# The second feed-forward's down product: seven products for eight in 14 of its 44 steps, and the residual kept in HBM

## The chip, the cores and the metric

The kernel runs on one core of a Trainium2 chip, as one program on its five engines: TensorE (PE, matrix products into the eight banks of PSUM), ScalarE (ACT) and VectorE (DVE, elementwise), GpSimd (POOL), and SyncE (SP), which issues most of the transfers. The metric is the device time of one execution in microseconds (us), the median of three runs. The profile is one execution, and its span runs from the first to the last instruction of the program.

## The reference

A decoder block over 256 tokens and 16 meta tokens that are put ahead of them, 2048 wide, in float32: a half-step SwiGLU feed-forward, a mixing block with two short convolutions, and a second half-step feed-forward. Then a norm, and the meta tokens are dropped:

```python
def swiglu(h, w_gate, w_up, w_down):
    return (jax.nn.silu(h @ w_gate) * (h @ w_up)) @ w_down

hs = hs + FFN_RES_SCALE * swiglu(rmsnorm(hs, ffn1_norm[l]), ffn1_w_gate[l], ffn1_w_up[l], ffn1_w_down[l])
hs = hs + token_mixing(rmsnorm(hs, mix_norm[l]), w_in[l], ...)
hs = hs + FFN_RES_SCALE * swiglu(rmsnorm(hs, ffn2_norm[l]), ffn2_w_gate[l], ffn2_w_up[l], ffn2_w_down[l])
out = rmsnorm(hs, final_norm)
return out[:, N_META:]
```

The change lies in the third line: the product of the second feed-forward's activations (256 x 5632) with `ffn2_w_down` (5632 x 2048), and in what is added to it and how it is normed.

## The kernel before

All weights stream from HBM in blocks of 128 x 1024 float32 (512 KB). Precision is kept by splitting every operand into two parts of a shorter type, a high part and a low rest: a product of two tiles is three matmuls, high x high, low x high, high x low. A weight block goes through four engines. SP loads it into one of four buffers `raw` (`load`, L394, waits until the low part of four blocks before is made). ScalarE makes the high part (`high`, L733, the instruction is L739; it waits for the load and until TensorE has used the block four before, `block_used`). VectorE makes the low part (`low`, L973, the instruction is L977). TensorE multiplies (it waits for `lo_ready`). High and low parts have four buffers each, so three blocks can lie ready ahead of TensorE.

The stages follow each other: gu1 and down1 (first feed-forward), ag, cv, b, out_sc, out_cf (mixing), gu2 (gate and up of the second feed-forward: 22 groups of 8 blocks) and down2 (the down product). In gu2 a group gives two tiles of 128 channels by 256 tokens: `finish` takes them from PSUM, applies Silu, multiplies, and splits the result into `a_both` (steps 0 to 2, two to four blocks into the next group). On ScalarE and VectorE the groups of gu2 run in a loop of two groups each.

In down2 the tokens are on the partitions of the result: the activations are loaded into TensorE as weights, 128 channels by 128 tokens, and 512 columns of `ffn2_w_down` stream through. `last_group` (L649) does four groups of 512 columns, each of 22 blocks, a block being 2 tiles of 128 rows of the weights by 512 columns: per block 2 row tiles x 2 token halves x 3 matmuls = 12, into two banks. After each group VectorE adds half of it to the residual (L1126), ScalarE sums the squares (`token_squares`, L756), and VectorE multiplies by the norm's gain (`token_gain`, L1132).

The residual `res` has the channels on the partitions, so it must be turned: VectorE transposes squares of 32 x 32 in place during gu2 (`turn_residual`, L1303, and L1297), and ScalarE's queue issues 32 transfers that put the squares in place, from SBUF to SBUF in pieces of 32 elements, two after each of the blocks 4 to 19 of down2 (`move_residual`, L766). The last 512 columns of the second token half are not moved: TensorE adds them by four transposing products (L681).

At the end the last group's last four blocks are taken for one token half first, so that its norm can run while TensorE does the other half. The tail is the loop at L1333 on VectorE and L952 on ScalarE, and six transfers of the output (L453, L456, L966).

## Time and profile before

| | us |
|---|---|
| median of three runs | 1846.93 (1845.04 to 1865.7) |
| the profiled execution | 1847.86 |
| its span | 1846.1 |
| TensorE busy | 1836.4 (99%) |
| VectorE busy | 1094.0 (59%) |
| ScalarE busy | 899.6 (49%) |
| read from HBM, written to it | 339.02 MB, 2.10 MB |

A matmul's row gives the time from its start to its modelled end, and matmuls overlap: what one costs is the distance between the starts of two. The chain of waits goes back from the last instruction to what released each; its shares say which engine the time hung on. For a transfer the profile gives the time from its issue to its landing. down2 runs from 1598.2 us to 1838.5, and the tail behind it to 1846.1.

### The profile page before, as it was taken

The page shows a single profiled execution, that of the slowest core. Times are in us where ns is not written, and L with a number is a line of the kernel's source. Part 1 is how long each engine was busy: PE and PEld are TensorE (multiplying, and loading weights), DVE is VectorE, ACT ScalarE, POOL GpSimd, SP SyncE. Part 2 cuts the span into 40 slices and gives each one's busy share as a digit, 9 for nine tenths or more (in the row PEclk, how much of TensorE's full clock was granted, in tenths as well). Part 3 has the DMA queues.
Part 4 walks back from the last instruction along what each step waited for, and adds up shares of the span by engine and source line. Part 5 has one row for each costly group of instructions (what it writes and reads, how often), then busy time and mean ns, then how long its engine had stood idle before and what let it go on. Part 6 is the DMA issues. An engine that isn't in the chain of part 4 may idle for free.

```text
span 1846.1 us, 34859 instructions
## 1 busy us (share of the span) xinstructions
PE 1836.4 (99%) x14389; PEld 1792.5 (97%) x14389; DVE 1094.0 (59%) x1235; ACT 899.6 (49%) x1146; POOL 5.8 (0%) x16
## 2 busy tenths in 40 slices
PE   9999999999999999999999999999999999999998
PEld 9999999999999999999999999999999999988886
DVE  7555555555554455469899888555555555544554
ACT  7444334344443444359888665444444444443443
POOL 1000000000000000000000000000000000000000
PEclk9999999999999999999999999999999999999999
DMA  7655555555567777755655566666666666786564
GB/s 231 193 176 179 173 181 174 178 178 175 181 173 180 176 178 179 179 175 173 189 183 176 179 206 184 198 192 193 192 192 193 193 193 193 220 228 195 194 194 138
DMA packets 298208, 344.13 MB, mean 186 GB/s; under 512 B 25487, under 2 KB 238833, under 8 KB 298000
## 3 DMA queue, kind: packets, MB, share of 16 engines
q1 hardware_dynamic: 282672, 340.44, 60.8%
q10 hardware_dynamic: 15168, 2.37, 0.8%
q8 instruction: 59, 0.97, 0.2%
q14 instruction: 21, 0.17, 0.0%
q0 software_dynamic: 288, 0.19, 0.0%
HBM read 339.02 MB, written 2.10 MB: 185 GB/s over the span
## 4 chain that ended last, share of the span: by engine, by line
PE 98%; ACT 1%; DVE 1%; DMA 0%; issue 0%; DVEq 0%; ACTq 0%
PE ps L533 28%; PE ps L531 28%; PE ps L532 28%; PE ps L665 4%; PE ps L667 4%; PE ps L666 4%; ACT tap_product L850 0%; DMA raw<-in_w_out 0%; PE ps L513 0%; PE ps L493 0%; DVE w_same__lo L977 0%; ACT w_same__hi L739 0%; ACT y_f L867 0%; DVE y_f L1098 0%; ACT o_tok L962 0%
## 5 line engine op out<-in xcount | busy, mean ns | idle before, releaser
L533 PE MATMUL ps<-x_hi,w_class__lo 128*128 128x272 f32 (+2 forms) x3200 | 901.8, 282 | 0.0
L531 PE MATMUL ps<-x_hi,w_class__hi 128*128 128x272 f32 (+2 forms) x3200 | 901.0, 282 | 0.1
L532 PE MATMUL ps<-x_lo,w_class__hi 128*128 128x272 f32 (+2 forms) x3200 | 900.4, 281 | 0.0
L977 DVE TENSOR_TENSOR w_class__lo<-raw,w_class__hi 128x1024 fp32r<-128x1024 f32 x400 | 489.3, 1224 | 417.8 <-ACT w_class__hi L739 416.3
L739 ACT ACTIVATE w_class__hi<-raw 128x1024 fp32r<-128x1024 f32 x400 | 424.2, 1061 | 564.5 <-PE ps L533 564.4
L532 PEld LDWEIGHTS ps<-x_lo,w_class__hi 128*128 128x128 f32 x3200 | 602.3, 188 | 0.0
L531 PEld LDWEIGHTS ps<-x_hi,w_class__hi 128*128 128x128 f32 x3200 | 601.5, 188 | 0.3 <-PE ps L547 0.3
L533 PEld LDWEIGHTS ps<-x_hi,w_class__lo 128*128 128x128 f32 x3200 | 601.7, 188 | 0.0
L977 DVE TENSOR_TENSOR w_same__lo<-raw,w_same__hi 128x1024 fp32r<-128x1024 f32 x200 | 244.2, 1224 | 253.8 <-ACT w_same__hi L739 253.6
L739 ACT ACTIVATE w_same__hi<-raw 128x1024 fp32r<-128x1024 f32 x200 | 211.6, 1060 | 315.9 <-PE ps L533 171.6
L533 PE MATMUL ps<-a_hi,w_same__lo 128*128 128x272 f32 x640 | 183.4, 287 | 0.0
L531 PE MATMUL ps<-a_hi,w_same__hi 128*128 128x272 f32 x640 | 183.4, 287 | 0.0
L532 PE MATMUL ps<-a_lo,w_same__hi 128*128 128x272 f32 x640 | 183.3, 286 | 0.0
L665 PE MATMUL ps<-w_same__hi,a_both 128*128 128x512 f32 x352 | 137.0, 389 | 0.0
L667 PE MATMUL ps<-w_same__lo,a_both 128*128 128x512 f32 x352 | 136.9, 389 | 0.0
L666 PE MATMUL ps<-w_same__hi,a_both 128*128 128x512 f32 x352 | 136.9, 389 | 0.0
L532 PEld LDWEIGHTS ps<-a_lo,w_same__hi 128*128 128x128 f32 x640 | 120.6, 188 | 0.0
L531 PEld LDWEIGHTS ps<-a_hi,w_same__hi 128*128 128x128 f32 x640 | 120.5, 188 | 0.0
L533 PEld LDWEIGHTS ps<-a_hi,w_same__lo 128*128 128x128 f32 x640 | 120.5, 188 | 0.0
L850 ACT ACTIVATE tap_product<-z,par 128x256 f32<-128x256 f32 x232 | 98.7, 494 | 0.0
L667 PEld LDWEIGHTS ps<-w_same__lo,a_both 128*128 128x128 f32 x352 | 66.1, 188 | 13.9
L666 PEld LDWEIGHTS ps<-w_same__hi,a_both 128*128 128x128 f32 x352 | 66.1, 188 | 13.7
(178 smaller groups left out, 1506.6 us busy)
## 6 DMA issues: line engine op xcount, KB each, us to landing
raw<-in_ffn_w_up SPq DMA_DIRECT2D x176, 512.0 KB, 3.5
raw<-in_ffn_w_down SPq DMA_DIRECT2D x176, 512.0 KB, 5.0
raw<-in_ffn_w_gate SPq DMA_DIRECT2D x175, 512.0 KB, 3.5
raw<-in_w_in SPq DMA_DIRECT2D x80, 512.0 KB, 3.7
raw<-in_w_out SPq DMA_DIRECT2D x32, 512.0 KB, 4.7
x_tok<-in_x SPq DMA_DIRECT2D x4, 512.0 KB, 8.6
gain_tok<-in_final_norm SPq DMA_DIRECT2D x1, 1024.0 KB, 4.7
o_tok<-res ACTq DMA_DIRECT2D x16, 64.0 KB, 5.9
```

The costliest lines, as they stand in the source:

```text
L531: pe.matmul(dst, w_high, act_high, start=first, stop=False)
L532: pe.matmul(dst, w_high, act_low, start=False, stop=False)
L533: return pe.matmul(dst, w_low, act_high, start=False, stop=last)
L665: pe.matmul(dst, a_hi[:, k, toks], w_high, start=k == 0, stop=False)
L666: pe.matmul(dst, a_lo[:, k, toks], w_high, start=False, stop=False)
L667: m = pe.matmul(dst, a_hi[:, k, toks], w_low, start=False, stop=k == KF - 1)
L739: act.activation(block_weights(phase, g, i)[0], raw_rows(phase, s), ACT.Copy).then_inc(hi_ready, 1)
L850: act.activation(tap_product[:, q % PRODUCTS, c % 2, :], z[:, c, 2 + n:2 + n + SEQ], ACT.Copy, scale=cf_tap(2 + n, c)).then_inc(cf_product, 1)
L977: dve.tensor_tensor(w_lo, raw_rows(phase, s), w_hi.bitcast(F32), ALU.subtract).then_inc(lo_ready, 1)
```

## The change

down2 now has two groups of 1024 columns, each of 22 steps. A step is two blocks: the same two row tiles (k0, k1) for the left and for the right 512 columns, each a block of its own. A step of eight products (`eight_products`) is 24 matmuls, those of before in another order, into four banks ("outcomes": token half x column half). In the steps 2, 5, 8, 11, 13, 15 and 17 of each group (`SEVEN`) the 2 x 2 products of tiles are made by Strassen's scheme in Winograd's form: seven products, 21 matmuls. It takes sums of tiles as operands. Of the activations they are made once in gu2, for seven of its 22 groups (`combine_tokens`: four operations of 128 x 128 on VectorE, a split of 128 x 384 on ScalarE and VectorE). Of the weights they are made in each such step: `combine_weights` (four operations of 128 x 512 on VectorE, each waiting for the one before; the second changes the right block's raw buffer in place, so that ScalarE's high part of that block waits for it, `diff_first`), `diff_hi` (128 x 1536 on ScalarE) and `low_difference` (128 x 1536 on VectorE). There is one buffer for them, so the next `combine_weights` waits for `diff_used`, the end of the step of seven before. Four of the products gather in four more banks, the others go into the outcomes' banks; after step 17, `add_parts` adds the four into the output tile by eight operations on VectorE.

The residual is turned whole in gu2, and goes from there in 32 transfers of 64 KB, in pieces of 32 elements, to HBM: into `out`, where the result will lie (`move_residual`, now two after each of the blocks 0 to 15 of gu2's groups 2 and 3). In the first half of down2 it comes back in eight transfers of 256 KB (`place_residual`, one after each of the blocks 8 to 15). That frees `res` for the sums of activations. The transposing products are gone. The gain comes in four pieces, after the blocks 22 to 25 of down2. On ScalarE and VectorE gu2's groups stand one after another in the program, without a loop.

In the tail the last two steps take the first token half first, then the second half's left, then its right columns. The first addition of a product to the residual, its squares and its scaling follow in that order.

The core of the diff:

```diff
+    G_LAST = G_D // 2
...
+    SEVEN = (2, 5, 8, 11, 13, 15, 17)
+    N_SEVEN = len(SEVEN)
...
+             ("gu2", G_FF, N_GU), ("down2", G_LAST, 2 * N_DOWN)]
     block0, group0, n_groups, n_blocks = {}, {}, {}, {}
...
             n = n_groups[phase]
+            if phase == "gu2":
+                for g in range(n):
+                    body(g, g % 2)
+                return
...
+                    start_block("down2", g, 2 * i)
+                    if g == 0:
+                        pe.wait_ge(alo_ready["gu2"], i + 1)
+                        pe.wait_ge(more_low, n + 1)
+                    w_high, w_low = block_weights("down2", g, 2 * i)
+                    three(product_bank(g, 0), act(0, first), w_high[:, 0, :], w_low[:, 0, :], once, last)
+                    three(outcome_bank(g, 0, 0), act(1, first), w_high[:, 1, :], w_low[:, 1, :],
+                          False, False).then_inc(block_used, 1)
+                    start_block("down2", g, 2 * i + 1)
+                    w_high, w_low = block_weights("down2", g, 2 * i + 1)
+                    three(product_bank(g, 1), act(0, second), w_high[:, 0, :], w_low[:, 0, :], once, last)
+                    three(outcome_bank(g, 0, 1), more(2), w_high[:, 1, :], w_low[:, 1, :],
+                          False, False).then_inc(block_used, 1)
+                    pe.wait_ge(diff_low, N_SEVEN * g + n + 1)
+                    three(product_bank(g, 3), more(0), diff_hi[:, 0, :], diff_lo[:, 0, :], once, last)
+                    three(product_bank(g, 2), more(1), diff_hi[:, 1, :], diff_lo[:, 1, :], once, last)
+                    three(outcome_bank(g, 1, 0), act(1, second), diff_hi[:, 2, :], diff_lo[:, 2, :],
+                          False, False).then_inc(diff_used, 1)
...
+                    if i in SEVEN:
+                        seven_products(i)
+                    else:
+                        eight_products(i)
...
-                    for h in range(HALVES):
+                            start_block("down2", g, 2 * i + c)
+                            m = half_block(i, c, 0)
+                    m.then_inc(tile_done, 1)
+                    for c in range(2):
                         for i in range(split, N_DOWN):
-                            if h == 0:
-                                start_block("down2", g, i)
-                            m = half_block(i, h)
+                            m = half_block(i, c, 1)
                         m.then_inc(tile_done, 1)
...
+                    act.wait_ge(res_turned, TURNS)
+                for n in (2 * (b - begin), 2 * (b - begin) + 1) if begin <= b < begin + SQUARES * SQUARES * HALVES // 2 else ():
+                    q, s = n % SQUARES, n // SQUARES
+                    toks = slice(s * SQUARE, (s + 1) * SQUARE)
+                    placed = out[0, toks, :].rearrange("p (t q j) -> p t q j", q=SQUARES, j=SQUARE)
+                    act.dma_start(placed[:, :, q, :], res[q * SQUARE:(q + 1) * SQUARE, :, META + toks.start:META + toks.stop]
+                                  ).then_inc(res_moved, 16)
...
+            def place_residual(b):
...
-                    act.dma_start(placed[:, :, q, :], turned).then_inc(res_moved, 16)
+                    act.wait_ge(res_moved, 16 * HALVES * SQUARES ** 2)
+                if first <= b < first + 2 * SET:
+                    h, cols = (b - first) // G_D, out_pieces[(b - first) % G_D]
+                    act.dma_start(o_tok[:, h, cols], out[0, h * P:(h + 1) * P, cols]).then_inc(res_placed, 16)
...
+            def down_twice():
+                for g in range(G_LAST):
+                    for b in range(2 * N_DOWN):
+                        i, c = divmod(b, 2)
+                        if i in SEVEN and c == 1:
+                            act.wait_ge(diff_first, N_SEVEN * g + SEVEN.index(i) + 1)
+                        high("down2", g, b)
+                        if i in SEVEN and c == 1:
+                            n = N_SEVEN * g + SEVEN.index(i)
+                            act.wait_ge(diff_set, 3 * n + 3)
+                            act.activation(diff_hi[:, :, :], diff_sum[:, :, :], ACT.Copy).then_inc(diff_high, 1)
+                        if g == 0:
...
+                        if b == 2 * SEVEN[-1] + 3:
+                            act.wait_ge(diff_used, N_SEVEN * (g + 1))
+                            act.activation(partial[:, 0, :], ps[:, product_bank(g, 0), :], ACT.Copy).then_inc(first_copied, 1)
...
+            def combine_tokens(g):
+                n = SEVEN.index(g)
+                k0, k1 = t2[:, 0, 0:P], t2[:, 1, 0:P]
+                k0_second, k1_second = t2[:, 0, P:SEQ], t2[:, 1, P:SEQ]
+                sums = more_sums[n][:, :, :]
+                dve.wait_ge(pair_product, n + 1)
+                if n >= 2:
+                    dve.wait_ge(res_moved, 16 * HALVES * SQUARES ** 2)
+                dve.tensor_tensor(sums[:, 0, :], k0, k0_second, ALU.subtract).then_inc(more_sum, 1)
+                dve.wait_ge(more_sum, 3 * n + 1)
+                dve.tensor_tensor(k0_second, k0_second, k1_second, ALU.add).then_inc(prod_ready["gu2"], 1)
+                dve.wait_ge(prod_ready["gu2"], g + 1)
+                dve.tensor_tensor(sums[:, 1, :], k0_second, k0, ALU.subtract).then_inc(more_sum, 1)
+                dve.wait_ge(more_sum, 3 * n + 2)
+                dve.tensor_tensor(sums[:, 2, :], k1, sums[:, 1, :], ALU.subtract).then_inc(more_sum, 1)
...
+            def combine_weights(g, i):
...
+                n = N_SEVEN * g + SEVEN.index(i)
+                sides = [slot("down2", g, 2 * i + c) for c in range(2)]
+                for c in range(2):
+                    dve.wait_ge(raw_loaded[sides[c]], 16 * turn("down2", g, 2 * i + c) + (16 if sides[c] else 0))
+                left, right = (raw_rows("down2", s) for s in sides)
...
+                dve.tensor_tensor(sums[:, 0, :], right[:, 1, :], right[:, 0, :], ALU.subtract).then_inc(diff_set, 1)
+                dve.wait_ge(diff_set, 3 * n + 1)
+                dve.tensor_tensor(right[:, 0, :], right[:, 0, :], left[:, 0, :], ALU.subtract).then_inc(diff_first, 1)
+                dve.wait_ge(diff_first, n + 1)
+                dve.tensor_tensor(sums[:, 1, :], right[:, 1, :], right[:, 0, :], ALU.subtract).then_inc(diff_set, 1)
+                dve.wait_ge(diff_set, 3 * n + 2)
+                dve.tensor_tensor(sums[:, 2, :], left[:, 1, :], sums[:, 1, :], ALU.subtract).then_inc(diff_set, 1)
...
+            def low_difference(g, i):
+                dve.wait_ge(diff_high, N_SEVEN * g + SEVEN.index(i) + 1)
+                dve.tensor_tensor(diff_lo[:, :, :], diff_sum[:, :, :], diff_hi[:, :, :].bitcast(F32),
+                                  ALU.subtract).then_inc(diff_low, 1)
...
+            def down_twice():
+                after = SEVEN[-1] + 2
+                for g in range(G_LAST):
+                    for b in range(2 * N_DOWN):
+                        i, c = divmod(b, 2)
+                        if i in SEVEN and c == 0:
...
+                        if g == 0 and b in (2, 3, 4):
+                            finish("gu2", G_FF - 1, b - 2)
+                        if g == 1 and b == 1:
+                            dve.wait_ge(block_used, before_block("down2", 1, 0))
+                            dve.wait_ge(part_added, PARTS)
+                            for h in range(HALVES):
+                                for side in range(2):
+                                    add_outcome(0, h, side)
+                        if g == 1 and b in (2 * SEVEN[0] + 2, 2 * SEVEN[0] + 3):
...
+            dve.wait_ge(part_added, 2 * PARTS)
+            dve.wait_ge(tile_done, 1)
+            add_outcome(1, 0, 0)
+            add_outcome(1, 0, 1)
+            last_norm(0)
+            dve.wait_ge(tile_done, 2)
+            add_outcome(1, 1, 0)
+            scale_last(0, 2)
+            scale_last(0, 3)
+            dve.wait_ge(tile_done, 3)
+            add_outcome(1, 1, 1)
+            last_norm(1)
+            scale_last(1, 2)
+            scale_last(1, 3)
```

The program's order shows what TensorE, VectorE and the tail make of it.

TensorE in down2 before, at the border of two blocks of the first group (`w_same__hi` and `w_same__lo` are the split weight block, the number is its buffer; `a_both` are the split activations):

```order
L665 MATMUL ps<-w_same__hi_95,a_both 128x512
L666 MATMUL ps<-w_same__hi_95,a_both 128x512
L667 MATMUL ps<-w_same__lo_99,a_both 128x512
L665 MATMUL ps<-w_same__hi_96,a_both 128x512 [waits alo_ready_gu2,lo_ready]
L666 MATMUL ps<-w_same__hi_96,a_both 128x512
L667 MATMUL ps<-w_same__lo_100,a_both 128x512
```

TensorE now, in the first step of seven, from the start of its right block (`more_hi`, `more_lo` are split sums of activations, `diff_hi`, `diff_lo` split sums of weights):

```order
L703 MATMUL ps<-w_same__hi_96,a_both 128x512 [waits lo_ready]
L704 MATMUL ps<-w_same__hi_96,a_both 128x512
L705 MATMUL ps<-w_same__lo_100,a_both 128x512
L703 MATMUL ps<-w_same__hi_96,more_hi_184 128x512
L704 MATMUL ps<-w_same__hi_96,more_lo_191 128x512
L705 MATMUL ps<-w_same__lo_100,more_hi_184 128x512
L703 MATMUL ps<-diff_hi,more_hi_184 128x512 [waits diff_low]
L704 MATMUL ps<-diff_hi,more_lo_191 128x512
L705 MATMUL ps<-diff_lo,more_hi_184 128x512
```

A block was 12 matmuls and is now 6 in a step of seven; 9 more follow that read sums of weights, and the first of these waits for `diff_low`.

VectorE in down2 before, at the end of the first group (the additions take the group's two halves from PSUM):

```order
L977 TENSOR_TENSOR w_same__lo_99<-raw,w_same__hi_95 128x1024 [waits hi_ready]
L1126 SCALAR_TENSOR_TENSOR o_tok<-ps,o_tok 128x512 [waits res_moved,block_used]
L1126 SCALAR_TENSOR_TENSOR o_tok<-ps,o_tok 128x512 [waits res_moved]
L977 TENSOR_TENSOR w_same__lo_100<-raw,w_same__hi_96 128x1024 [waits hi_ready]
L977 TENSOR_TENSOR w_same__lo_101<-raw,w_same__hi_97 128x1024 [waits hi_ready]
```

VectorE now, around the last step of seven of the second group (`raw` is the loaded block):

```order
L1110 TENSOR_TENSOR w_same__lo_99<-raw,w_same__hi_95 128x1024 [waits hi_ready]
L1110 TENSOR_TENSOR w_same__lo_100<-raw,w_same__hi_96 128x1024 [waits hi_ready]
L1291 TENSOR_TENSOR diff_sum<-raw 128x512 [waits diff_used,raw_loaded3,raw_loaded2]
L1293 TENSOR_TENSOR raw<-raw 128x512 [waits diff_set]
L1295 TENSOR_TENSOR diff_sum<-raw 128x512 [waits diff_first]
L1297 TENSOR_TENSOR diff_sum<-raw,diff_sum 128x512 [waits diff_set]
L1110 TENSOR_TENSOR w_same__lo_101<-raw,w_same__hi_97 128x1024 [waits hi_ready]
L1110 TENSOR_TENSOR w_same__lo_102<-raw,w_same__hi_98 128x1024 [waits hi_ready]
L1302 TENSOR_TENSOR diff_lo<-diff_sum,diff_hi 128x1536 [waits diff_high]
```

Ahead of the two low parts of the step stand four operations that wait for both of its loads and for the end of the step of seven before, and behind them the low part of the sums.

VectorE's last rows before (`tok` holds the norm's numbers by token):

```order
L1363 TENSOR_SCALAR o_tok<-o_tok,tok 128x512 [waits gain_halved,tok_read,last_newton0]
L1363 TENSOR_SCALAR o_tok<-o_tok,tok 128x512 x2
L1366 SCALAR_TENSOR_TENSOR o_tok<-o_tok,tok,gain_tok 128x512
L1343 TENSOR_REDUCE tok<-tok_sums 128x1 [waits sums_set]
L1346 TENSOR_SCALAR tok<-tok 128x1 [waits sums_begun]
L1349 SCALAR_TENSOR_TENSOR tok<-tok_sums,tok 128x1 [waits sums_set,sums_begun]
L1352 RECIPROCAL tok<-tok 128x1 [waits last_sd]
L1354 SCALAR_TENSOR_TENSOR tok<-tok 128x1 [waits last_newton1]
L1356 TENSOR_SCALAR tok<-tok 128x1 [waits last_newton1]
L1358 TENSOR_TENSOR tok<-tok 128x1 [waits last_newton1]
L1363 TENSOR_SCALAR o_tok<-o_tok,tok 128x512 [waits gain_halved,tok_read,last_newton1]
L1366 SCALAR_TENSOR_TENSOR o_tok<-ps,tok,gain_tok 128x512
```

VectorE's last rows now:

```order
L1346 SCALAR_TENSOR_TENSOR o_tok<-ps,o_tok 128x512 [waits tile_done,last_newton0]
L1596 SCALAR_TENSOR_TENSOR o_tok<-o_tok,tok,gain_piece_207 128x512
L1596 SCALAR_TENSOR_TENSOR o_tok<-o_tok,tok,gain_piece_208 128x512
L1346 SCALAR_TENSOR_TENSOR o_tok<-ps,o_tok 128x512 [waits tile_done]
L1575 TENSOR_REDUCE tok<-tok_sums 128x1 [waits sums_set]
L1578 TENSOR_SCALAR tok<-tok 128x1 [waits sums_begun]
L1581 SCALAR_TENSOR_TENSOR tok<-tok_sums,tok 128x1 [waits sums_set,sums_begun]
L1584 RECIPROCAL tok<-tok 128x1 [waits last_sd]
L1586 SCALAR_TENSOR_TENSOR tok<-tok 128x1 [waits last_newton1]
L1588 TENSOR_SCALAR tok<-tok 128x1 [waits last_newton1]
L1590 TENSOR_TENSOR tok<-tok 128x1 [waits last_newton1]
L1596 SCALAR_TENSOR_TENSOR o_tok<-o_tok,tok,gain_piece_207 128x512 [waits last_newton1]
```

The addition that the second token half's right columns wait for now stands behind the scalings of the first half, and those behind the first half's norm.

## Rows read from the trace of the kernel before

**Rows 1.** The page: span, and the chain of waits by engine.
```profile
span 1846.1 us, 34859 instructions
...
PE 98%; ACT 1%; DVE 1%; DMA 0%; issue 0%; DVEq 0%; ACTq 0%
```
**Rows 2.** Busy time by stretch: a part of gu2, and down2's start.
```profile
core 0: us, PE busy (x) PEld busy (x) DVE busy (x) ACT busy (x) POOL busy (x), PEclk, DMA share, GB/s
1163.00:1207.00 44.00, 44.00 (x391) 44.00 (x390) 24.74 (x25) 19.48 (x21) 0.00 (x0) 1.00 0.61 192
...
1601.40:1647.40 46.00, 46.00 (x205) 38.09 (x204) 21.45 (x18) 18.30 (x19) 0.00 (x0) 1.00 1.05 261
```
**Rows 3.** Groups of down2 and the tail: count, busy us, mean ns, idle.
```profile
L665 PE MATMUL ps<-w_same__hi,a_both 128*128 128x512 f32 x352 | 137.0, 389 | 0.0
...
L977 DVE TENSOR_TENSOR w_same__lo<-raw,w_same__hi 128x1024 fp32r<-128x1024 f32 x85 | 104.2, 1226 | 116.6 <-ACT w_same__hi L739 116.6
L739 ACT ACTIVATE w_same__hi<-raw 128x1024 fp32r<-128x1024 f32 x85 | 90.1, 1060 | 137.3 <-PE ps L667 132.4 <-DMA raw<-in_ffn_w_down 3.3 <-PE ps L533 1.7
```
**Rows 4.** Waits in down2: us in total, times, longest.
```profile
ACT w_same__hi L739 <- PE ps L667: 132.4, 82, 2.6
```
**Rows 5.** Timeline of TensorE: the first and last of the last 60 matmuls.
```profile
1824.78 0.39 PE L665 MATMUL ps<-w_same__hi,a_both 128*128 128x512 f32 x1
...
1838.15 0.39 PE L667 MATMUL ps<-w_same__lo,a_both 128*128 128x512 f32 x1
```
**Rows 6.** Chain of waits in order of time, at the transposing products.
```profile
1810.41 0.89 PE ps L681 x8
```
**Rows 7.** Timeline of VectorE: two dependent operations, and four low parts in a row.
```profile
1039.96 0.68 DVE L1156 TENSOR_TENSOR zc<-zc,tap_product 128x512 f32<-128x512 f32 x1
1040.68 0.69 DVE L1160 TENSOR_TENSOR zc<-zc,zd 128x512 f32<-128x512 f32 x1
...
1079.81 4.62 DVE L977 TENSOR_TENSOR w_same__lo<-raw,w_same__hi 128x1024 fp32r<-128x1024 f32 x4
```
**Rows 8.** Loads issued one by one in down2, 1740 to 1795 us.
```profile
DMA to landing us min/median/max: 4.2/4.8/5.0
```
**Rows 9.** Six loads issued close together in out_cf, 1074.5 to 1085 us.
```profile
L398 SPq DMA_DIRECT2D raw<-in_w_out x6: 367/368/368, 1075.3 to 1084.5; - x6
...
DMA to landing us min/median/max: 4.1/5.5/6.2
```
**Rows 10.** Queues and issues, 1601 to 1648 us (q10 is ScalarE's queue).
```profile
q1 hardware_dynamic: 5221, 10.45, 74.2%
q10 hardware_dynamic: 14848, 1.84, 29.6%
...
raw<-in_ffn_w_down SPq DMA_DIRECT2D x18, 512.0 KB, 5.9
```
**Rows 11.** Loads of gu2, 1163 to 1207 us: KB, us to landing.
```profile
raw<-in_ffn_w_gate SPq DMA_DIRECT2D x9, 512.0 KB, 4.4
```
**Rows 12.** Timeline of VectorE in the tail.
```profile
1833.14 0.69 DVE L1340 SCALAR_TENSOR_TENSOR o_tok<-o_tok,ps 128x512 f32<-128x512 f32 x1 [3.06 <-PE ps L667]
...
1836.13 0.17 DVE L1352 RECIPROCAL tok<-tok 128x1 f32<-128x1 f32 x1 [1.29 <-ACT tok L957]
...
1836.97 1.28 DVE L1363 TENSOR_SCALAR o_tok<-o_tok,tok 128x512 f32<-128x512 f32 x3
...
1840.64 0.48 DVE L1363 TENSOR_SCALAR o_tok<-o_tok,tok 128x512 f32<-128x512 f32 x1
1841.04 0.74 DVE L1366 SCALAR_TENSOR_TENSOR o_tok<-ps,tok,gain_tok 128x512 f32<-128x512 f32 x1
```
**Rows 13.** Timeline of ScalarE in the tail.
```profile
1833.86 0.63 ACT L760 ACTIVATE sq_tok<-o_tok 128x512 f32<-128x512 f32 x1 [5.04 <-DVE o_tok L1340]
...
1834.60 1.28 ACT L957 ACT_TABLE_LOAD   x1
...
1838.58 0.60 ACT L763 ACTIVATE sq_tok<-ps 128x512 f32<-128x512 f32 x1 [2.48 <-PE ps L667]
```

## What the change will do to the time

> **What bounds the kernel now.** I read the page first: a span of 1846.1 us, and a chain of waits that is TensorE for 98% [rows 1]. TensorE is busy without a gap in each stage looked at, and its granted clock is 1.00, the higher of its two levels [rows 2]. So a second saved on TensorE is a second saved, as long as the engines that feed it keep ahead. Then the groups of the last stage: 3 x 352 = 1056 matmuls of 512 columns, 85 ScalarE splits of 1.06 us and 85 VectorE splits of 1.23 us [rows 3]. A matmul's own 389 ns overlaps its neighbours', so its price is the pitch: from the first to the last of 60 rows 13.37 us pass, 13.37 / 59 = 0.2266 us each [rows 5]. A weight block is 12 matmuls, 2.72 us. Third, the waits: ScalarE's split waits 82 times for TensorE to free a weight buffer [rows 4], so the feeders are ahead, and both have slack: VectorE 1.23 of 2.72 us.
>
> The profiled execution took 1847.86 us, 1.76 us more than its span, and 0.93 us more than the median of the three runs (1846.93). The sum goes against 1847.86.
>
> **What the change removes.** Of 44 steps (two weight blocks, 24 matmuls), 14 issue 21. The order shows it: 1056 matmuls of 512 columns become 1014. 42 x 0.2266 = 9.5 us. The eight transposing matmuls that added the last part of the residual go too: 0.9 us of the chain [rows 6]. Gross 10.4 us, 0.56% of the time, all of it on TensorE, in a stage where nothing else is the bound. This is also the most that can be won.
>
> **What it adds to VectorE.** For a step of seven: four dependent operations of 128x512 (L1291 to L1297 of the changed kernel) and one low part of 128x1536. Two dependent operations of that size start 0.72 us apart [rows 7], so 4 x 0.72 = 2.9 us. 1024 columns take 1.23 us [rows 3] and 512 take 0.69 [rows 7], 0.54 more per 512, so 1536 take about 1.8 us. With two ordinary splits (four in a row take 4.62 us, 1.15 each [rows 7]) VectorE has 7.0 us for a step on which TensorE spends 21 x 0.2266 = 4.8 us. It is paid by the neighbours. Where steps of seven stand two apart (11, 13, 15, 17), VectorE needs 2.9 + 1.8 + 4 x 1.15 = 9.3 us for the two steps and TensorE 45 x 0.2266 = 10.2. It fits, with 0.9 us over. ScalarE takes 1.06 us for 1024 columns and 0.63 for 512 [rows 3, 13], so about 1.5 for the 1536 of diff_hi, and 4 x 1.06 + 1.5 = 5.7 us: no bound.
>
> The sharper limit is a loop. combine_weights waits for both raw blocks of its step, and it stands ahead of the low parts that free raw buffers. From the issue of the second load: landing t, four operations 2.9, two low parts 2.35, four handovers of 0.04 (1838.54 to 1838.58 [rows 5, 13]), and the load for the step two later is issued. So t + 5.4 (2.9 + 2.35 + 0.15) must not exceed 10.2: t up to 4.8 us. Loads that go out singly land in 4.2 to 5.0, median 4.8 [rows 8]. But here they go out in pairs 1.2 us apart, and such a burst, six of the same size and row layout, landed in 4.1 to 6.2, median 5.5 [rows 9]. There are three such intervals in each half of the columns, six in all. The wait for diff_low stands after four of the seven products, and reckoned from diff_used it is due 24 + 12 = 36 matmuls, 8.2 us, later against 7.0 of work, so each half has about 1 us in hand. Loss = 6 x (t - 4.8) - 2: nothing at t = 5.0, 2.2 us at 5.5, 6.4 us at 6.2. I take t = 5.3, between the single loads and the burst's median, since here two go out together and not six: 1.0 us. Bounds 0 and 6.4.
>
> Three other waits are new; I cost them at nothing, with their cover. (a) At block 1 of the second half VectorE waits for the first half's last product, then adds four outcomes (4 x 0.69 = 2.8 us). Queued behind are the low part of block 2 (done 4.0 us after that product, due at 2 x 2.72 = 5.4) and the first combination: done by 2.8 + 2.35 + 2.9 + 2.35 + 1.8 = 12.2 us, due after 4 blocks and 12 products, 13.6. (b) ScalarE stands at diff_used after step 17 to copy one product (0.6 us); two split blocks, 5.4 us, lie ahead of TensorE. (c) In the gate/up stage seven groups get four operations of 128x128 and a low part of 128x384, below 2.5 us together, against 1.2 us idle in each block of 2.72 on VectorE (24.74 of 44.00 us busy over 16.2 blocks [rows 2]) and three blocks of weights ahead. If that cover is gone, each costs the difference, about 1 us.
>
> **The residual.** Before, 32 transfers in 128-byte pieces ran beside the first 16 blocks of the last stage, and DMA was full there (share 1.05, [rows 2]); the stage's loads still landed in 5.9 us and TensorE missed nothing [rows 2, 10]. These pieces took 29.6% of 47 us [rows 10], 13.9 us of all 16 engines for 1.84 MB; now it is 2.1 MB, 15.9 us. They go out on ScalarE's queue in groups 2 and 3 of the gate/up stage, over 16 blocks or 43.5 us, where loads fill 0.61 [rows 2]. At the same price 15.9 / 43.5 = 37%, together 98%: it fits as it did before. What no row shows is the price of 128-byte pieces written to HBM and not to SBUF. Bounds: 1x and, with no row near it, 4x. A load there lands in 4.4 us [rows 11] and is due four blocks less a split after its issue, 10.9 - 1.1 = 9.8: 5.4 us in hand. I take 1x, since the transfers of before moved pieces of the same size at the same pace, two a block, and keep 4x for the range. The page "DMA: Bandwidth & Descriptors" of the Trainium skill, section "Specifications", says that transfers of less than 512 B make a DMA engine read, modify and write, and its section "Why small descriptors are slow (HBM only)" that transfers between SBUF and SBUF are spared. No row here shows pieces written to HBM, so the trace neither agrees nor differs; by that rule this part of the change is a step backwards and the sum would be rival B's, by the row it costs nothing. Reading back is 2.1 MB in 2 KB rows over 8 blocks, lighter than what it replaces; the gain's 1 MB moves from the start of the stage to its 22nd block.
>
> **The tail.** TensorE ends at 1838.15 + 0.39 = 1838.54 [rows 5]; call it 0. Before, ScalarE squares PSUM directly at +0.04 and the root's steps are done at +2.10 (1840.64) [rows 12, 13]. After, the first row half is free 24 products earlier, at -5.4. VectorE: two additions of 0.69 to -4.0; ScalarE two squares of 0.74 to -3.2, table and root 1.53 (1834.60 to 1836.13) to -1.7; VectorE's steps 0.84 to -0.8 [rows 12, 13]. Only then, in its order, addition (1, first), two scalings of 0.74, and the last addition, done at +2.1 where its data came at 0. Square, root and steps take the 2.06 us they took before (1838.58 to 1840.64): +4.2, or +3.8 if operations overlap as back-to-back ones do; 1.7 to 2.1 late. The last two scalings are 0.74 each for 0.48 and 0.74 [rows 12]: 0.3 more. I take 2.2 us; bounds 1.5 and 3.
>
> **Sum.** 1847.86 - 9.5 - 0.9 + 2.2 + 1.0 = 1840.7 us; 0.93 off for the profiled execution against the median: about 1840.
>
> **Rivals.** Likeliest, 69%: as summed, 1836.5 (no stall, tail cheaper) to 1843.
> Rival A, 17%: the loop through loads and VectorE becomes the bound. For it: 9.3 of 10.2 us, and the burst's landing. Against: six loads there, two here. At t = 6.2 the loss is 6.4 in place of 1.0 and the time 1845.4; at 7.0, 11.2 and 1850.2. Range 1843 to 1853.
> Rival B, on the other side, 10%: 128-byte writes to HBM hold up the gate/up loads and ScalarE's queue. For it: no room at 98%. Against: 5.4 us in hand, and an equal load that was borne before [rows 2, 10]. At twice the price demand is 61 + 73 = 134% for 43.5 us, 14.8 us behind, less 5.4: 9.4 lost, 1849.4, slower than before. It decides from about 1.9x (7 us lost). At four times it would be 41 us lost, 1881. The rule of the Trainium skill named above speaks for this rival. I give 10% in all, most of it near 2x.
> The remaining 4%: better than 1836.5, if the last additions don't queue as I walked them.
> That the change does less than it says is excluded by the order: 42 matmuls and the eight transposes are gone.
>
> **The numbers.** Range 1836 to 1852: the likeliest case, most of A, a part of B; the likeliest one's own is 1836.5 to 1843. The measurement can tell about 2%, 37 us, from no change. A gain of 37 us is out of reach (10.4 at most): 0.5%. A loss of it needs B beyond four times or both rivals together: 1.5%. The rest, 98%, is within 2%.
>
> **What would show it.** In the changed profile: 1014 matmuls of 512 columns at a pitch of 0.227 us; no gap on TensorE in the gate/up stage (else B: its split blocks wait for DMA, the pieces' share far over 37% of groups 2 and 3); gaps in front of the fifth product of steps 13 to 17 in both halves (A), with VectorE over 9 tenths there and loads landing above 5.3; the end of the span 9.5 to 10 us behind TensorE's last product, 7.6 before. The prediction is wrong if the last stage, 240 us before, doesn't shrink to about 230.

## The result and the profile after

The changed kernel takes 1837.66 us (median of 20 runs, 1836.46 to 1857.3), the kernel before, run in alternation, 1846.26. The medians make 0.9953, half a per cent faster; the ratio of the comparison is 0.994, 95% interval 0.9915 to 0.9966, clearly more than the measurement's scatter. A few runs some 20 us above the rest (four of before, one now) are in this ratio, and a single one of 2609.0 us before is not; apart from these before took 1844.54 to 1848.13 us and the changed kernel 1836.46 to 1840.77, which don't overlap. The forecast was 1840.0 us, range 1836 to 1852, and 98% for a change within 2%.

The page of the changed kernel, span and chain of waits by engine, as in [rows 1]:

```profile
span 1834.7 us, 34582 instructions
...
PE 98%; DVE 1%; ACT 1%; issue 0%; DVEq 0%; ACTq 0%
```

TensorE still sets the end, so the stages can be measured on it. Timeline of TensorE, the first matmul of down2 in the kernel before, then the first and the last in the changed one:

```profile
1598.08 0.39 PE L665 MATMUL ps<-w_same__hi,a_both 128*128 128x512 f32 x1
```

```profile
1595.44 0.39 PE L703 MATMUL ps<-w_same__hi,a_both 128*128 128x512 f32 x1
...
1825.06 0.39 PE L705 MATMUL ps<-w_same__lo,a_both 128*128 128x512 f32 x1
```

From 1595.44 to 1825.06 + 0.39 down2 takes 230.0 us. Before it took 240.46 (from 1598.08 to the last one's end at 1838.54 [rows 5]). That is 10.4 us less: the 9.5 of the 42 matmuls and the 0.9 of the transposing ones, and nothing lost. From TensorE's end the span goes on for 9.3 us, 7.5 before: 1.8 us more. Net 8.6 us, the distance of the medians. (The two profiled spans lie 11.4 us apart; 2.6 of it is that down2 began earlier in this execution.)

Busy time by stretch (columns as in [rows 2]), and the queues of the first of them, as in [rows 10]:

```profile
1163.00:1207.00 44.00, 44.00 (x391) 44.00 (x390) 26.43 (x30) 19.92 (x22) 0.00 (x0) 1.00 0.90 233
1597.00:1820.00 223.00, 223.00 (x985) 184.65 (x985) 175.90 (x181) 111.88 (x110) 0.00 (x0) 1.00 0.64 207
```

```profile
q1 hardware_dynamic: 8579, 8.51, 64.6%
q10 hardware_dynamic: 13728, 1.71, 25.2%
```

While the residual goes out to HBM, TensorE runs 391 matmuls in 44 us as before, and DMA is at 0.90. The gate/up loads land in 4.8 to 4.9 us (median), 4.4 before [rows 11]. In down2 TensorE is busy for 223.00 of 223.00 us. VectorE's share there is 79%, 48% before (113.5 of 236 us). Waits in down2, as in [rows 4]:

```profile
ACT w_same__hi L831 <- PE ps L705: 49.5, 34, 3.7
ACT w_same__hi L831 <- DVE raw L1293: 28.8, 11, 3.8
DVE diff_sum L1291 <- DMA raw<-in_ffn_w_down: 20.4, 8, 4.2
```

ScalarE waited 82 times for TensorE, 132.4 us; now it is 34 times and 49.5 us. Two new waits stand beside it: ScalarE's high part of the right block for the second operation of the combination (L1293), and the combination for its loads. The feeders are close behind TensorE now, and the experiments ask how close.

### The profile page after: what moved, and what is told of

Read it like the earlier page. It is cut to its first block, busy times and chain, and to the rows that moved or that the text cites. A ratio compares the mean times of both kernels' runs of the same rounds, so it can differ in the third digit from the quotient of the medians.

```text
span 1834.7 us, 34582 instructions
## 1 busy us (share of the span) xinstructions
PE 1823.3 (99%) x14339; PEld 1781.4 (97%) x14339; DVE 1169.2 (64%) x1351; ACT 924.7 (50%) x1171; POOL 5.5 (0%) x15
## 4 chain that ended last, share of the span: by engine, by line
PE 98%; DVE 1%; ACT 1%; issue 0%; DVEq 0%; ACTq 0%
PE ps L577 28%; PE ps L579 28%; PE ps L578 28%; PE ps L704 4%; PE ps L703 4%; PE ps L705 4%; ACT tap_product L975 0%; PE ps L559 0%; PE ps L539 0%; DVE o_tok L1596 0%; DVE o_tok L1346 0%; DVE y_f L1239 0%; ACT sq_tok L854 0%; PE ps L608 0%; DVE y_f L1234 0%
## 5 line engine op out<-in xcount | busy, mean ns | idle before, releaser
L704 PE MATMUL ps<-w_same__hi,a_both 128*128 128x512 f32 x282 | 109.7, 389 | 0.0
L703 PE MATMUL ps<-w_same__hi,a_both 128*128 128x512 f32 x282 | 109.7, 389 | 0.0
L705 PE MATMUL ps<-w_same__lo,a_both 128*128 128x512 f32 x282 | 109.7, 389 | 0.0
L577 PE MATMUL ps<-y_both,w_same__hi 128*128 128x256 f32 x256 | 71.2, 278 | 0.4 <-DVE w_same__lo L1110 0.2
L578 PE MATMUL ps<-y_both,w_same__hi 128*128 128x256 f32 x256 | 70.7, 276 | 0.0
```

Of the source, the lines that this page charges most:

```text
L577: pe.matmul(dst, w_high, act_high, start=first, stop=False)
L578: pe.matmul(dst, w_high, act_low, start=False, stop=False)
L703: pe.matmul(dst, act_high, w_high, start=begins, stop=False)
L704: pe.matmul(dst, act_low, w_high, start=False, stop=False)
L705: return pe.matmul(dst, act_high, w_low, start=False, stop=ends)
```

## Experiments

A comparison's interval is 0.2 to 0.4% to each side, and the median of the kernel before itself lies at 1845.48 to 1847.46 us from one alternation to the next. So effects of 1 or 2 us are read from the traces: the length of down2 on TensorE (230.02 us in both profiles of the changed kernel) and the tail (9.29).

**The 42 matmuls alone.** One more product in each step of seven:

```diff
+                    three(outcome_bank(g, 1, 1), act(1, first), w_high[:, 1, :], w_low[:, 1, :], False, False)
                     three(outcome_bank(g, 0, 0), act(1, first), w_high[:, 1, :], w_low[:, 1, :],
```

> The changed kernel with one more product of three matmuls in each step of seven, so 42 matmuls come back and all else of the change stays (the extra product goes into the fourth block of outcomes, whose values are therefore not the reference's). Theory (the last stage is paced by TensorE's matmuls alone, the loads, VectorE's sums and the transfers are hidden): the stage between its first matmul and its last gets 42 x 0.2266 = 9.5 us longer, 230.0 to 239.5 us, the tail stays 9.3 us, and the median is 9.5 us above that of the changed kernel, so about 1 us above the kernel before (the tail's 1.8 less the 0.9 of the transposing matmuls). Rival (the changed kernel's last stage is held by the loop of loads and VectorE and merely hides it): part of the 42 matmuls falls into slack and the stage grows by clearly less than 9.5, say 5 us.

TensorE's first and last matmul of down2:

```profile
1597.78 0.39 PE L703 MATMUL ps<-w_same__hi,a_both 128*128 128x512 f32 x1
...
1836.93 0.39 PE L705 MATMUL ps<-w_same__lo,a_both 128*128 128x512 f32 x1
```

down2 239.54 us, tail 9.29, median 1847.75 (ratio 1.0046, interval 1.0016 to 1.0076). The stage grew by 9.52 us, 0.2267 for each matmul: the gain of 9.5 us is the matmuls left out. With them back the rest of the change costs, by the traces, the tail's 1.8 us less the 0.9 of the transposes; the median lies 2.3 us above the kernel before's in this alternation (1845.48), which is too coarse to show it.

**Steps of seven two apart.** In each half six short intervals in place of three:

```diff
-    SEVEN = (2, 5, 8, 11, 13, 15, 17)
+    SEVEN = (5, 7, 9, 11, 13, 15, 17)
```

> Steps of seven at 5, 7, 9, 11, 13, 15, 17 in place of 2, 5, 8, 11, 13, 15, 17: six intervals of two steps in each half instead of three. The steps' work is the same. By the loop of the prediction a cycle of two steps has 10.2 us of TensorE's work and needs t + 5.4 us, where t is the landing of the second step's loads: at the 4.95 us landed in the steady part of the changed kernel it is 10.35 us, so 6 x 0.15 = 0.9 us, mostly under the 2 us that a first step hides: 0. But in the first half the seventeen pieces of the closing gain fall into this dense part, where loads took 6.1 to 8.9 us: one or two cycles of 11.5 to 14 us, 3 to 5 us lost there, last stage 233 to 235 us and a gap of TensorE before a fifth product near step 11. Rival (landing slack is larger than the formula says, the stage is paced by TensorE): 230.0 us and no gap over 0.3 us.

down2 232.54 us, 1840.0 us: 2.5 us lost, a little less than the 3 to 5 expected. One gap of 2.1 us. Landing of the eight loads issued from 1644 to 1660 us, and the timeline of VectorE and TensorE there:

```profile
DMA to landing us min/median/max: 4.7/5.7/7.0
```

```profile
1663.24 0.69 DVE L1291 TENSOR_TENSOR diff_sum<-raw 128x512 f32<-128x512 f32 x1 [3.22 <-DMA raw<-in_ffn_w_down]
...
1666.02 2.35 DVE L1110 TENSOR_TENSOR w_same__lo<-raw,w_same__hi 128x1024 fp32r<-128x1024 f32 x2
...
1667.30 0.50 PE L703 MATMUL ps<-w_same__hi,a_both 128*128 128x512 f32 x1 [1.75 <-DVE w_same__lo L1110]
```

The combination waits 3.22 us for the late load, and the low part of the step's first weights stands behind it on VectorE: 1666.02 + 1.22 = 1667.24, and TensorE starts at 1667.30. So the gap is there, after the gain's burst as expected, but ahead of the first product of the step, not of the fifth. In the second half no transfer but the loads is under way. The time between that low part's end and the first product shrinks there from 1.13 us at step 7 and 9 to 0.72, 0.65, 0.47 and 0.05 at step 17: the loop is longer than 10.2 us by 0.1 to 0.4 in each cycle, and six such intervals use up the reserve.

**The same with the gain fetched late.** In SyncE's program:

```diff
-                        if g == 0 and N_DOWN <= i < N_DOWN + G_D:
-                            n = i - N_DOWN
+                        if g == 0 and 38 <= i < 38 + G_D:
+                            n = i - 38
```

> Steps of seven at 5 to 17, two apart, as in the run before, and the four pieces of the closing gain are fetched after blocks 38 to 41 of the first half, behind its last step of seven, in place of blocks 22 to 25. In the run before TensorE stood still once, 2.1 us at 1667.3, before the first product of step 13, and loads issued from 1645 to 1660 landed in 5.5 to 7.1 us. Theory (the burst of the gain's pieces made those loads late, and the loop of loads and VectorE turned that into a gap): the loads land in 3.8 to 5.7 us as in the later steps, no gap, last stage 230.0 us in place of 232.6. Rival (six intervals of two steps in a row are too many for the loop whatever the loads do): the gap stays or moves, 231 us or more.

down2 231.12 us, 1840.99 us. The gap of 2 us is gone; in its place stand several, none above 0.3 us, 1.1 us in all. Waits of TensorE's weight loads:

```profile
PEld ps L703 <- DVE w_same__lo L1110: 1.3, 4, 0.5
PEld ps L703 <- DVE diff_lo L1302: 0.9, 4, 0.2
```

Both sides were half right. The burst made the large gap; without it loads land in 5.1 us (median of 18), and six intervals in a row are still at the limit, with the first and the fifth product held up alike.

**The low part first.** Two apart, gain as in the changed kernel, and on VectorE the lines below; on SyncE, not shown, the load that refills the first weights' buffer waits for the combination too:

```diff
+                        low("down2", g, b)
                         if i in SEVEN and c == 0:
                             combine_weights(g, i)
-                        low("down2", g, b)
```

> Steps of seven at 5 to 17, two apart, gain as in the changed kernel, but VectorE takes the low part of a step's first weights before the four operations that combine weights, not after them; the load that refills those weights' buffer waits for the combination's end, as it does now. Theory (the gap of 2.1 us ended with the low part of the first weights, which stood behind the combination, which waited for the late second load; the fifth product, which needs the combined weights, comes 2.7 us later and had its operand 0.1 us before its time): the first product no longer waits, the step's second weights and the fifth product are then the ones that wait for the same late load, some 0 to 1 us: last stage 230.0 to 231.2 us in place of 232.6. Rival (the late load itself is the limit, by whichever product it is seen): a gap of 2 us as before, now ahead of the third or fifth product, 232.5 us.

down2 230.02 us, 1838.93 us, no gap. VectorE at the place of the gap:

```profile
1659.88 1.23 DVE L1113 TENSOR_TENSOR w_same__lo<-raw,w_same__hi 128x1024 fp32r<-128x1024 f32 x1 [0.83 <-ACT w_same__hi L834]
1661.28 0.69 DVE L1294 TENSOR_TENSOR diff_sum<-raw 128x512 f32<-128x512 f32 x1 [0.18 <-DMA raw<-in_ffn_w_down]
```

The low part now lies in the time in which VectorE waited for the second load (3.22 us before, 0.18 now). Behind the late load stand then the four operations and one low part, not two. The loads are as slow as before (median 5.7 us), so it is the order that made them cost something.

**More VectorE in the loop.** Two repeats of the combination's first operation (later waits for `diff_set` count the two more, not shown):

```diff
-                dve.tensor_tensor(sums[:, 0, :], right[:, 1, :], right[:, 0, :], ALU.subtract).then_inc(diff_set, 1)
-                dve.wait_ge(diff_set, 3 * n + 1)
+                for e in range(3):
+                    dve.tensor_tensor(sums[:, 0, :], right[:, 1, :], right[:, 0, :], ALU.subtract).then_inc(diff_set, 1)
+                    dve.wait_ge(diff_set, 5 * n + e + 1)
```

> The changed kernel, whose first operation of the weights' combination is done three times over in each step of seven: 2 x 0.72 = 1.44 us of VectorE more in the loop, nothing else. Theory (in the dense steps, two apart, the low part of a step's first weights is ready 0.7 to 1.1 us before TensorE wants it, and the loop's cycle is t + 5.4 us against 10.2): now the cycle is t + 6.85, with t of 4.2 to 5.0 in these steps 0.8 to 1.6 us over, less the slack of 0.7 to 1.1 us once in each half: three intervals in each half give 1.5 to 4 us each half, last stage 233 to 237 us, gaps before a first product at steps 13, 15 and 17. Rival (loads wait longer than they must, so a later VectorE only eats their slack): 230 us.

down2 244.52 us, 1853.0 us: 14.5 us lost, not 3 to 7. Twelve of the 14 steps of seven wait, those three apart too. TensorE's waits in down2, step 5 of the second half, and the first matmuls of steps 11 and 13 of the first:

```profile
PE ps L703 <- DVE w_same__lo L1110: 10.0, 11, 1.6
```

```profile
1738.96 2.15 DVE L1292 TENSOR_TENSOR diff_sum<-raw 128x512 f32<-128x512 f32 x3 [1.51 <-issue]
...
1744.47 0.50 PE L703 MATMUL ps<-w_same__hi,a_both 128*128 128x512 f32 x1 [0.42 <-DVE w_same__lo L1110]
```

```profile
1655.33 0.50 PE L703 MATMUL ps<-w_same__hi,a_both 128*128 128x512 f32 x1 [0.85 <-DVE w_same__lo L1110]
...
1667.38 0.50 PE L703 MATMUL ps<-w_same__hi,a_both 128*128 128x512 f32 x1 [1.47 <-DVE w_same__lo L1110]
```

In the changed kernel the first low part of step 5 is ready 2.41 us ahead of its product. Here the combination is 1.44 us longer, and it starts 1.5 us later too, since the low parts that let its loads go stand behind the combination before: 1.44 twice is more than 2.41. So against the reserve ahead of a product an added operation counts twice, and the theory had counted it once. Around the loop it counts once, as the theory had it: steps 11 and 13 begin 12.05 us apart, with a second load that lands in 5.34 us, and over the six intervals two apart (11.2 to 12.2 us each, 10.2 without a wait) 10.0 of the 14.5 us are lost. Some 4 us are lost in the intervals three apart, which the theory had left out.

**Steps of seven side by side.**

```diff
-    SEVEN = (2, 5, 8, 11, 13, 15, 17)
+    SEVEN = (11, 12, 13, 14, 15, 16, 17)
```

> Steps of seven at 11 to 17 without a step of eight between them. Theory (the single set of three differences is the loop: it is written only after the seventh product of the step before, and the fifth product of the next needs it): a cycle is about 2.9 (four operations) + 2.35 (low part of ScalarE and VectorE) + 0.15 + the three products that read it, 9 x 0.2266 = 2.04, so 7.4 us or more beside 4.76 us of TensorE's work in a step of seven: 6 intervals x 2 halves x 2.7 = 32 us at least, and with the loads' landing of 4 to 5 us in the loop up to 4.3 x 12 = 50 us. Last stage 262 to 282 us, a gap of TensorE before each fifth product, waits of TensorE for VectorE's L1301-like low difference. Rival (the differences of a step do not wait, only VectorE's share counts): nothing, 230 us.

down2 305.9 us, 1914.78 us: 75.9 us lost. Waits in down2, the timeline of TensorE, a stretch of two gaps, and the part of it behind the first:

```profile
DVE diff_sum L1291 <- PE ps L705: 53.0, 12, 6.0
...
PE ps L703 <- DVE w_same__lo L1110: 50.4, 12, 4.2
```

```profile
1865.32 0.50 PE L703 MATMUL ps<-w_same__hi,a_both 128*128 128x512 f32 x1 [4.20 <-DVE w_same__lo L1110]
...
1866.53 0.63 PE L704 MATMUL ps<-w_same__hi,a_both 128*128 128x512 f32 x1
1866.96 0.63 PE L705 MATMUL ps<-w_same__lo,a_both 128*128 128x512 f32 x1
```

```profile
1860.00:1880.00 20.00, 11.60 (x36) 8.57 (x35) 14.50 (x16) 7.92 (x7) 0.00 (x0) 0.83 0.28 89
...
1866.20:1869.40 3.20, 3.20 (x9) 2.52 (x8) 1.87 (x2) 0.40 (x1) 0.00 (x0) 0.50 0.77 226
```

The combination waits for the seventh product of the step before and the next first product for the low part behind the combination: all in a row. So the gaps stand ahead of the first product, not of the fifth as expected. Twelve gaps of 4.59 - 0.23 = 4.36 us make 52.3 us, a little over the 50 at the upper end of the theory. The other 23.6 are TensorE's clock: after each standstill the next seven to fourteen matmuls start 0.43 us apart and not 0.227, at a granted clock of 0.50, the lower of its two levels (last row; 0.83 over the whole stretch). The theory had no such term.

**The residual in thick bursts.**

```diff
-                for n in (2 * (b - begin), 2 * (b - begin) + 1) if begin <= b < begin + SQUARES * SQUARES * HALVES // 2 else ():
+                for n in range(8 * (b - begin), 8 * (b - begin) + 8) if begin <= b < begin + SQUARES * SQUARES * HALVES // 8 else ():
```

> The changed kernel with the 32 transfers of the residual to HBM issued eight behind a block over four blocks, in place of two over sixteen, in the gate and up stage. The same bytes, four times the rate: by the measured 25.2% of the 16 engines at two a block, 101% at eight, with the loads' 65% together 166% for some 11 us, so 7 us of transfers too many, and ScalarE issues 8 x 0.62 = 5.0 us of them in a block of 2.7 us, so it falls 2.3 us plus its own work behind in each. Theory (the transfers are free only since they are thin): loads or high parts come late and TensorE stands still 2 to 8 us in that stage, and the median rises by as much. Rival (four buffers of loads and the slack of ScalarE take it up): nothing, 1837.5 us.

1850.03 us. From 1163 to 1185 us TensorE does 114 matmuls where the changed kernel does 197; 83 x 0.1125 (44 us by 391) is 9.3 us lost, more than the 2 to 8 expected: 6.7 us of standing still, and most of the rest at a lower clock (0.92 granted in the stretch). The stretch in the changed kernel and here, TensorE's wait, the landing of the loads, and ScalarE with its queue:

```profile
1163.00:1185.00 22.00, 22.00 (x197) 22.00 (x196) 12.44 (x13) 9.56 (x11) 0.00 (x0) 1.00 0.98 245
...
1163.00:1185.00 22.00, 15.30 (x114) 14.70 (x113) 8.28 (x9) 7.58 (x9) 0.00 (x0) 0.92 0.73 149
```

```profile
PE ps L577 <- DVE w_class__lo L1110: 6.7, 3, 2.6
...
DMA to landing us min/median/max: 3.5/3.8/5.1
```

```profile
1169.37 6.09 ACTq L866 DMA_DIRECT2D out_y<-res  x8
1175.56 1.06 ACT L831 ACTIVATE w_class__hi<-raw 128x1024 fp32r<-128x1024 f32 x1 [5.16 <-issue]
```

Not DMA: its share is 0.73, where the changed kernel bears 0.98 without a wait, and the loads land sooner than there (3.8 us, 4.9). ScalarE issues eight transfers for 6.09 us between two high parts that TensorE wants 2.7 us apart. That is 0.76 us an issue, 0.63 in the changed kernel's pairs; why is open. So the transfers are hidden as long as ScalarE has time to issue them.

**The tail's order.** Addition (1, first) ahead of the first half's scaling as now, but the scaling `scale_last(0, 3)` inside the last norm, behind its first steps (`last_norm` calls it there; its body is not shown):

```diff
             scale_last(0, 2)
-            scale_last(0, 3)
             dve.wait_ge(tile_done, 3)
             add_outcome(1, 1, 1)
-            last_norm(1)
+            last_norm(1, lambda: scale_last(0, 3))
```

> Two moves in the tail alone: the first scaling of the first half's last outcome is no longer ahead of the second half's sums, but between the sum of squares and the Newton steps of the second half's normalisation. Theory (the changed kernel's tail is 1.8 us longer than before, since VectorE finishes the Newton steps 3.85 us behind TensorE's last matmul and not 2.10): the operation of about 0.6 us that stood ahead falls into a wait for ScalarE, so the Newton steps end at about +3.2 us and the tail is 8.7 us in place of 9.3; the median falls by 0.6 us. Rival (the tail is set by the output's transfers and their queue, not by VectorE): the tail stays 9.3 us.

The tail is 8.71 us, down2 unchanged (230.05), the median the same within the scatter (1837.63). VectorE in the tail, TensorE's end at 1826.25:

```profile
1827.61 0.74 DVE L1598 SCALAR_TENSOR_TENSOR o_tok<-o_tok,tok,gain_piece 128x512 f32<-128x512 f32 x1
...
1829.52 1.41 DVE L1598 SCALAR_TENSOR_TENSOR o_tok<-o_tok,tok,gain_piece 128x512 f32<-128x512 f32 x2
```

The last scalings begin 3.27 us behind TensorE, 3.86 before, and the whole tail follows by the same 0.6: VectorE's order sets it.

**The changed kernel again, and eight steps of seven.** Three kernels side by side: the changed one untouched; `best`, with steps 3, 5, ... 17, the tail's order of above, three gain pieces late and the fourth behind the stage's last load; and `best_low_first`, the same with the low part first.

```diff
-    SEVEN = (2, 5, 8, 11, 13, 15, 17)
+    SEVEN = (3, 5, 7, 9, 11, 13, 15, 17)
```

> The changed kernel once more, untouched, against the kernel before in alternation. Theory (the prediction's sentence that a measurement of this kernel can tell about 2%, 37 us, from no change was wrong: its runs scatter by some 0.1 to 0.2% only): the ratio lies near 0.9953 (8.6 of 1846 us), its interval is a few tenths of a per cent wide and excludes 1. Rival (0.5% is not told from no change, the first comparison's interval was luck): the interval holds 1.

1836.99 us beside 1847.03, ratio 0.9938, interval 0.9908 to 0.9967: half a per cent is told from no change, a second time.

> Eight steps of seven in each half (3, 5, 7, ... 17, all two apart), the tail's two moves, the gain's pieces fetched late (three behind the last step of seven of the first half, the fourth at the very end). Six matmuls less: 6 x 0.2266 = 1.4 us. Theory (seven intervals of two steps are at the loop's limit: with six and the gain late, small gaps summed to 1.1 us): the 1.4 us are given back by gaps of 1 to 2 us, last stage 229.5 to 231 us, tail 8.7 us, median within 1 us of the changed kernel's. Rival (the loop holds): last stage 228.7 us.

down2 233.05 us: the gaps cost 4.4 us, more than the 1 to 2 expected and more than the 1.4 won. 1841.65 us.

> As the run beside it with eight steps of seven, and the low part of a step's first weights ahead of the combination on VectorE. Theory (that order took all gaps away where six intervals of two steps stood): no gap, last stage 230.02 - 1.36 = 228.66 us, tail 8.7 us, together 2.0 us less than the changed kernel: 1835.7 us. Rival (one step more in the row uses up what the order gained): 229.5 us or more with gaps before a third or fifth product.

down2 228.69 us, 1.33 less than the changed kernel, no gap; tail 8.75. 1836.26 us, ratio 0.9917, interval 0.9873 to 0.996; the lowest runs are 1834.06 and 1835.76 us. By the traces it is 1.9 us better than the changed kernel; the times of the two overlap, so they alone don't show it.

## Why the prediction was right and where it was wrong

**Gross gain, 10.4 us: right.** Measured 10.4, and the matmuls put back cost 9.52.

**"The measurement can tell about 2%, 37 us, from no change": wrong, and this is the step that failed.** The chances were worked out from it, and so 98% stood on no change. The interval of the comparison is 0.25% to each side, 5 us; the forecast of 1840, some 7 us below the kernel before, was by its own sum a change that can be told. The three runs shown of before (1845.04, 1846.93, 1865.7) seem to scatter by 1%, but most runs of one kernel lie within some 4 us and nearly all others some 20 us above; an interval over many runs sees through it. With 5 us in place of 37, most of the likeliest case and its gain belonged on "faster".

**The stall, 1.0 us taken: mis-sized, measured 0.** The loop is real: in the first half the second loads of steps 13 and 15 are issued 10.63 us apart (1653.27 and 1663.90), 5.38 of landing and 5.25 of the rest, where the prediction had t + 5.4. Where it was tried with loads landing in 5.1 us (steps two apart, gain late) it lost 1.1 us; the prediction's way of reckoning gives 12 x 0.3 - 2 x 1 = 1.6. In the changed kernel the twelve loads issued in the first half's dense part (1656 to 1684 us) landed in 3.8 to 5.6 us, median 4.8, and the 13 of the second half's (1766 to 1799 us) in 3.7 to 5.2:

```profile
DMA to landing us min/median/max: 3.8/4.8/5.6
...
DMA to landing us min/median/max: 3.7/4.7/5.2
```

The second loads of the six steps 13, 15 and 17, which are the t of the sum, landed in 5.4, 5.0, 3.9, 4.9, 4.7 and 5.0 us, 4.8 in the mean and not 5.3: t was put too near the burst of six. The reserve was named about right (1 us by half). VectorE and TensorE at step 15 of the first half, first and fifth product:

```profile
1671.72 2.35 DVE L1110 TENSOR_TENSOR w_same__lo<-raw,w_same__hi 128x1024 fp32r<-128x1024 f32 x2
1673.99 1.75 DVE L1302 TENSOR_TENSOR diff_lo<-diff_sum,diff_hi 128x1536 fp32r<-128x1536 f32 x1
```

```profile
1673.65 0.39 PE L703 MATMUL ps<-w_same__hi,a_both 128*128 128x512 f32 x1
...
1676.37 0.39 PE L703 MATMUL ps<-diff_hi,more_hi 128*128 128x512 f32 x1
```

The first low part ends at 1672.93, 0.72 us ahead of the first product, and `diff_low` at 1675.74, 0.63 us ahead of the fifth; the prediction looked at the fifth alone. The two come due within a tenth of a us of each other, and since the first product stands earlier in TensorE's program, it is there that the larger gaps of the experiments show.

**Rival A (the loop as the bound): did not come about, and stands 0.6 to 1.1 us away in the dense steps.** Two more operations in the loop (14.5 us lost), or three more short intervals in each half (1.1 to 2.5), bring it.

**Rival B (128-byte pieces to HBM hold up the loads): refuted.** TensorE has no gap in the stage. 13728 pieces took 25.2% of 16 engines for 44 us, 12.9 ns each; the pieces of before, from SBUF to SBUF, 29.6% of 47 us for 14848, 15.0 ns [rows 10]. The price is 0.86x, where I took 1x and the rival wanted 2x; in the bursts of eight it is 12.6 ns (13292 pieces, 47.4% of 22 us). The pieces of before ran while DMA was full, so how much of their 15.0 ns is the memory and how much the crowd is not shown. The loads beside them were held up by 0.5 us (4.9 us to landing, 4.4 before), a tenth of the 5.4 in hand. By the prediction's own terms the rival would have decided from 1.85x on; at 1.9x they give 7.8 us lost, not 7. The Trainium skill, page "DMA: Bandwidth & Descriptors", sections "Specifications" and "Why small descriptors are slow (HBM only)", lets one expect such writes to cost more than transfers within SBUF; this trace does not agree, and the measurement decides.

**The waits (a), (b), (c), priced at nothing: right.** No gap above 0.3 us stands on TensorE in the gate/up stage or in down2.

**The tail, 2.2 us taken: 1.8 measured,** inside its bounds of 1.5 and 3, though the sign of 9.5 to 10 us behind TensorE's last product was missed with 9.3. VectorE, TensorE's end at 1825.45:

```profile
1824.56 0.69 DVE L1346 SCALAR_TENSOR_TENSOR o_tok<-ps,o_tok 128x512 f32<-128x512 f32 x1
...
1825.17 1.41 DVE L1596 SCALAR_TENSOR_TENSOR o_tok<-o_tok,tok,gain_piece 128x512 f32<-128x512 f32 x2
...
1826.49 0.69 DVE L1346 SCALAR_TENSOR_TENSOR o_tok<-ps,o_tok 128x512 f32<-128x512 f32 x1
...
1829.31 1.41 DVE L1596 SCALAR_TENSOR_TENSOR o_tok<-o_tok,tok,gain_piece 128x512 f32<-128x512 f32 x2
```

The walk was right in each step: addition, two scalings and the last addition in a row, done at +1.73 (walked +2.1), the root's steps at +3.86 (walked +4.2, or +3.8 if operations overlap). They overlap: the lower figure holds.

**In sum:** 1847.86 - 10.4 + 1.8 + 0 - 0.93 = 1838.3, measured 1837.7.

## What to carry over

Work out the resolution from the scatter of the runs before giving chances: where most runs lie within 0.2%, a sum of half a per cent is a gain, not "no change". When work is moved from the bounding engine to its feeders, follow the loop of load, feeder and freed buffer, ask for each product how long before it its operand is ready, and set an added operation against that reserve twice: once for itself and once for the load that it delays. And in a queue in program order put what needs only early data ahead of what waits for late data: one exchanged line, with a wait that it needs, made room for eight steps of seven.

## What the runs showed of the hardware

Pieces of 128 bytes written to HBM took 12.6 to 12.9 ns of a DMA engine each, at DMA shares of 0.73 and 0.90; the same pieces within SBUF took 15.0, at a share of 1.05. In the run with steps of seven side by side each standstill of 4.2 us brought TensorE's granted clock to 0.50, its lower level, for the next seven to fourteen matmuls, which added some 2 us to each gap of 4.4.

The gate/up stage runs at two paces at a granted clock of 1.00: 2649 matmuls in 300 us in both kernels' profiles above, 2550 in those of `best` and `best_low_first`, 113 and 118 ns each, with no wait on TensorE. Over the stage's 4224 matmuls it makes 19 us, the distance of the highest runs (1857.3 and 1865.7 above) from the medians, and the profiled executions of `best` and `best_low_first` were such high runs (1860.35 and 1855.38 us). The slower pace can end within the stage: the kernel before had it up to 1130.7 us, the thick bursts up to 1183.8. What sets it is open. The kernel before, the changed kernel and `best`, busy time by stretch:

```profile
1200.00:1500.00 300.00, 300.00 (x2649) 300.00 (x2649) 169.14 (x167) 131.45 (x138) 0.00 (x0) 1.00 0.61 193
```

```profile
1200.00:1500.00 300.00, 300.00 (x2649) 300.00 (x2648) 176.78 (x192) 134.45 (x143) 0.00 (x0) 1.00 0.61 193
```

```profile
1200.00:1500.00 300.00, 300.00 (x2550) 300.00 (x2548) 172.25 (x194) 129.37 (x139) 0.00 (x0) 1.00 0.61 187
```
